# Attention heads of a two-layer trunk: probabilities one step earlier through TensorE, and the value product of each head by itself

**Profile.** One profiled execution on the slowest core, in us unless ns is written; L12 is line 12 of the kernel. 1 busy time (PEld: TensorE's weight loads), 2 busy tenths in 40 slices (PEclk: granted clock), 3 DMA queues, 4 the chain that ended last, 5 costly groups with the idle time before them and its releaser, 6 DMA issues.

```text
span 901.3 us, 12713 instructions
## 1 busy us (share of the span) xinstructions
PE 872.8 (97%) x5012; PEld 752.1 (83%) x5012; DVE 678.5 (75%) x1065; ACT 498.1 (55%) x724; POOL 28.1 (3%) x52
## 2 busy tenths in 40 slices
PE   8998999998999999999989999999899999999998
PEld 5888979987977888888868999998798778888886
DVE  6987999897797765774679968998769755763544
ACT  6555788465466434443473468955654844434431
POOL 1010000000000000000001100000000000000000
PEclk9999999999999999999999999999999999999999
DMA  9979835343645776787538974451264366555441
GB/s 373 425 305 393 305 121 191 137 172 133 257 187 185 282 263 250 262 309 270 202 124 345 372 269 157 146 212 70 94 280 148 140 229 232 188 185 187 166 161 47
DMA packets 29580, 197.72 MB, mean 219 GB/s; under 512 B 3537, under 2 KB 3793, under 8 KB 7506
## 3 DMA queue, kind: packets, MB, share of 16 engines
q1 hardware_dynamic: 23474, 154.83, 45.9%
q0 software_dynamic: 5760, 41.95, 12.4%
q10 hardware_dynamic: 288, 0.15, 0.1%
HBM read 195.86 MB, written 1.05 MB: 218 GB/s over the span
## 4 chain that ended last, share of the span: by engine, by line
PE 68%; DVE 21%; ACT 4%; DMA 4%; issue 3%; DVEq 0%; ACTq 0%; POOLq 0%
PE bank L582 14%; PE bank L584 14%; PE bank L583 14%; DVE w_lo L1377 8%; PE bank L543 5%; PE bank L545 5%; PE bank L544 5%; DMA raw<-in_slabs_dram 3%; DVE front L1384 2%; ACT w_hi L1006 2%; DVE score L1569 1%; PE bank L941 1%; DVE acc L1688 1%; DMA front<-in_ada_dram 1%; DVE x_t L1429 1%
## 5 line engine op out<-in xcount | busy, mean ns | idle before, releaser
L1377 DVE TENSOR_TENSOR w_lo<-raw,w_hi 128x2048 fp32r<-128x2048 f32 (+2 forms) x146 | 316.8, 2172 | 131.4 <-ACT w_hi L1006 129.8
L1006 ACT ACTIVATE w_hi<-raw 128x2048 fp32r<-128x2048 f32 (+2 forms) x146 | 264.2, 1810 | 150.3 <-PE bank L584 92.3
L582 PE MATMUL bank<-w_hi,h_hi 128*128 128x512 f32 x536 | 211.3, 394 | 7.5 <-DVE w_lo L1377 5.1
L584 PE MATMUL bank<-w_lo,h_hi 128*128 128x512 f32 x536 | 209.2, 390 | 0.0
L583 PE MATMUL bank<-w_hi,h_lo 128*128 128x512 f32 x536 | 208.9, 390 | 0.0
L582 PEld LDWEIGHTS bank<-w_hi,h_hi 128*128 128x128 f32 x536 | 100.6, 188 | 33.8 <-DVE w_lo L1377 7.0
L584 PEld LDWEIGHTS bank<-w_lo,h_hi 128*128 128x128 f32 x536 | 100.6, 188 | 21.4
L583 PEld LDWEIGHTS bank<-w_hi,h_lo 128*128 128x128 f32 x536 | 100.7, 188 | 20.2
L543 PE MATMUL bank<-h_hi,w_hi 128*128 128x256 f32 x384 | 111.6, 291 | 3.1 <-DVE w_lo L1377 3.0
L545 PE MATMUL bank<-h_hi,w_lo 128*128 128x256 f32 x384 | 108.6, 283 | 0.0
L544 PE MATMUL bank<-h_lo,w_hi 128*128 128x256 f32 x384 | 108.5, 283 | 0.0
(11 more groups left out here) (201 smaller groups left out, 1262.9 us busy)
## 6 DMA issues: line engine op xcount, KB each, us to landing
raw<-in_slabs_dram SPq DMA_DIRECT2D x124, 1024.0 KB, 4.9
front<-in_ada_dram POOLq DMA_DIRECT2D x29, 1024.0 KB, 6.6
acc<-in_ada_dram POOLq DMA_DIRECT2D x11, 1024.0 KB, 8.4
raw<-in_slabs_dram SPq DMA_DIRECT2D x16, 552.0 KB, 7.5
front<-in_ada_dram SPq DMA_DIRECT2D x5, 1024.0 KB, 12.3
raw<-in_slabs_dram SPq DMA_DIRECT2D x6, 768.0 KB, 6.7
proj<-in_ada_dram SPq DMA_DIRECT2D x2, 1024.0 KB, 12.2
x_t<-in_x_dram SPq DMA_DIRECT2D x2, 512.0 KB, 4.3
```

What stands on the lines that cost most here:

```text
L582: nc.tensor.matmul(o, hh, wh, start=first, stop=False)
L584: return nc.tensor.matmul(o, hh, wl, start=False, stop=final)
L1006: nc.scalar.activation(w_hi[:, n % RING, 0:w], raw[:, n % RING, 0:w], ACT.Copy).then_inc(hi_ready.sem, 1)
L1377: nc.vector.tensor_tensor(w_lo[:, n % RING, 0:w], raw[:, n % RING, 0:w], w_hi[:, n % RING, 0:w], ALU.subtract).then_inc(lo_ready.sem, 1)
```

**Timings so far.**

| what | value |
|---|---|
| median of 3 runs | 903.48 us (903.19 to 905.62) |
| the profiled execution | 903.48 us, its span 901.3 us |
| PE busy | 872.8 us (97%) |
| PE weight loads | 752.1 us (83%) |
| DVE busy | 678.5 us (75%) |
| ACT busy | 498.1 us (55%) |
| chain that ended last | PE 68%, DVE 21%, ACT 4%, DMA 4% |
| granted PE clock | 9 of 10 or more in all slices |

**Reference program.**

```python
s = jnp.einsum('bhqd,bhkd->bhqk', qi, k) * scale      # A; B and C also subtract slope * distance
s = jnp.where(kpos[None, :] <= qpos[:, None], s, -jnp.inf)
p = jax.nn.softmax(s, axis=-1)
out = jnp.einsum('bhqk,bhkd->bhqd', p, v)             # 64 columns for each head
...
g_a, g_b, g_c = jnp.split(jax.nn.sigmoid(gate_logits), 3, axis=-1)
merged = g_a * y_a + g_b * y_b + g_c * y_c
```

**Patch.** The lags are shortened. `turn_p` runs at step n for head n-2 (before n-3), the ACT copy of a transposed head likewise, and `normalize` for head n-1 (before n-2). `weigh_v` is issued for one head in each step from 3 on (before for a pair in every second step), with the two matmuls of that head one behind the other. ACT's `y_hi` of a pair moves from step 2·pair+6 to 2·pair+5, DVE's `y_lo` from 2·pair+7 to 2·pair+5. The loops end one step sooner. `p_sb` has 4 copies, `pt_sb` 2, the small vectors 2. The steps of the gate slabs, of `hi`, `lo`, the top keys and `ada_next` stay at the same n.

```diff
@@ TensorE
-                def weigh_v(pair):
-                    if pair == 0:
+                def weigh_v(n):
+                    kind, h = HEADS[n]
+                    at = {"a": P * h + A_NOPE, "b": C_BV + HD * h, "c": C_CV + HD * h}[kind]
+                    pair = n // 2
+                    if n == 0:
                         pe.wait_ge(gate_out.sem, gate_out.at(l, 8))
-                    if pair >= 2:
+                    if n % 2 == 0 and pair >= 2:
                         pe.wait_ge(y_lo_done.sem, y_lo_done.at(l, pair - 1))
-                    pe.wait_ge(pt_out.sem, pt_out.at(l, 2 * pair + 2))
...
-                    for e in range(2):
-                        nc.tensor.matmul(y[HD * e:HD * (e + 1), 0:T], proj[:, 0, at[e]:at[e] + HD],
-                                         pt_sb[(2 * pair + e) % 3][:, 0:T], start=True, stop=False,
...
-                    for e in range(2):
-                        nc.tensor.matmul(y[HD * e:HD * (e + 1), P:T], proj[:, 1, at[e]:at[e] + HD],
-                                         pt_sb[(2 * pair + e) % 3][:, T:T + P], start=False, stop=True,
...
+                    pe.wait_ge(pt_out.sem, pt_out.at(l, n + 1))
+                    r, y = HD * (n % 2), bank[2 + pair % 2]
+                    nc.tensor.matmul(y[r:r + HD, 0:T], proj[:, 0, at:at + HD], pt_sb[n % 2][:, 0:T],
+                                     start=True, stop=False, skip_group_check=True)
+                    nc.tensor.matmul(y[r:r + HD, P:T], proj[:, 1, at:at + HD],
+                                     pt_sb[n % 2][:, T:T + P], start=False, stop=True,
+                                     skip_group_check=True).then_inc(pv_done.sem, 1)
...
-                for n in range(NH + 4):
+                for n in range(NH + 3):
                     if 1 <= n < NH - 1:
                         scores(n + 1)
-                    if 3 <= n <= NH + 2:
-                        turn_p(n - 3)
-                    if n >= 5 and n % 2:
-                        weigh_v((n - 5) // 2)
+                    if 2 <= n <= NH + 1:
+                        turn_p(n - 2)
+                    if n >= 3:
+                        weigh_v(n - 3)
@@ ScalarE
-                for n in range(NH + 5):
+                for n in range(NH + 4):
...
-                    if 3 <= n <= NH + 2:
-                        m = n - 3
-                        act.wait_ge(p_tp.sem, p_tp.at(l, m + 1))
-                        if m >= 3:
-                            act.wait_ge(pv_done.sem, pv_done.at(l, m - 2))
-                        nc.scalar.activation(pt_sb[m % 3], bank[6 + m % 2][:, 0:P + T], ACT.Copy)\
+                    if 2 <= n <= NH + 1:
+                        act.wait_ge(p_tp.sem, p_tp.at(l, n - 1))
+                        if n >= 4:
+                            act.wait_ge(pv_done.sem, pv_done.at(l, n - 3))
+                        nc.scalar.activation(pt_sb[n % 2], bank[6 + n % 2][:, 0:P + T], ACT.Copy)\
...
-                    if n >= 6 and n % 2 == 0:
-                        pair = (n - 6) // 2
+                    if n >= 5 and n % 2:
+                        pair = (n - 5) // 2
@@ VectorE
-                    if n >= 5:
-                        dve.wait_ge(p_tp.sem, p_tp.at(l, n - 4))
+                    if n >= 4:
+                        dve.wait_ge(p_tp.sem, p_tp.at(l, n - 3))
...
-                for n in range(NH + 6):
+                for n in range(NH + 5):
...
-                    if 2 <= n <= NH + 1:
-                        normalize(n - 2)
-                    if n >= 7 and n % 2:
-                        pair = (n - 7) // 2
+                    if 1 <= n <= NH:
+                        normalize(n - 1)
+                    if 5 <= n < NH + 4 and n % 2:
+                        pair = (n - 5) // 2
```

More of the change, by code:

```diff
@@ L242, in build @@
         krss = small[:, 5:7]
-        negmax = [small[:, i:i + 2] for i in (10, 18, 48)]
-        rowsum = [small[:, i:i + 2] for i in (12, 20, 50)]
-        rinv = [small[:, i:i + 2] for i in (14, 22, 52)]
+        negmax = [small[:, 10 + 8 * i:12 + 8 * i] for i in range(2)]
+        rowsum = [small[:, 12 + 8 * i:14 + 8 * i] for i in range(2)]
+        rinv = [small[:, 14 + 8 * i:16 + 8 * i] for i in range(2)]
         top8 = small[:, 24:32]
@@ L262, in build @@
         relu_b = [acc[:, 1536 + 384 * i:1536 + 384 * (i + 1)] for i in range(4)]
-        p_sb = [acc[:, 384 * i:384 * (i + 1)] for i in range(5)]
-        pt_sb = [acc[:, 1920 + 384 * i:1920 + 384 * (i + 1)] for i in range(3)]
+        p_sb = [acc[:, 384 * i:384 * (i + 1)] for i in range(4)]
+        pt_sb = [acc[:, 2304 + 384 * i:2304 + 384 * (i + 1)] for i in range(2)]
         q_a = own[:, 0:1536]
@@ L819, in turn_p @@
                         last = nc.tensor.transpose(bank[6 + n % 2][:, j * P:(j + 1) * P],
-                                                   p_sb[n % 5][:, j * P:(j + 1) * P], ident)
+                                                   p_sb[n % 4][:, j * P:(j + 1) * P], ident)
                     last.then_inc(p_tp.sem, 1)
-                def weigh_v(pair):
-                    if pair == 0:
+                def weigh_v(n):
[3 more added lines that the diff above has]
+                    if n == 0:
@@ L836, in weigh_v @@
-                    for e in range(2):
-                        nc.tensor.matmul(y[HD * e:HD * (e + 1), 0:T], proj[:, 0, at[e]:at[e] + HD],
-                                         pt_sb[(2 * pair + e) % 3][:, 0:T], start=True, stop=False,
-                                         skip_group_check=True)
-                    for e in range(2):
-                        nc.tensor.matmul(y[HD * e:HD * (e + 1), P:T], proj[:, 1, at[e]:at[e] + HD],
-                                         pt_sb[(2 * pair + e) % 3][:, T:T + P], start=False, stop=True,
-                                         skip_group_check=True).then_inc(pv_done.sem, 1)
+                    pe.wait_ge(pt_out.sem, pt_out.at(l, n + 1))
@@ L1255, in expo @@
                     for t, (c0, c1) in enumerate(((0, P), (P, P + T))):
-                        nc.scalar.activation(p_sb[n % 5][:, c0:c1], p_sb[n % 5][:, c0:c1], ACT.Exp,
-                                             bias=negmax[n % 3][:, t:t + 1], scale=-1.0,
-                                             accum_out=rowsum[n % 3][:, t:t + 1]).then_inc(exped.sem, 1)
-                for n in range(NH + 5):
+                        nc.scalar.activation(p_sb[n % 4][:, c0:c1], p_sb[n % 4][:, c0:c1], ACT.Exp,
+                                             bias=negmax[n % 2][:, t:t + 1], scale=-1.0,
+                                             accum_out=rowsum[n % 2][:, t:t + 1]).then_inc(exped.sem, 1)
+                for n in range(NH + 4):
                     if n < NH:
@@ L1687, in scores_max @@
                         by = ss16[:, m:m + 1] if kind == "a" else -head_slope(kind, h)
-                        nc.vector.tensor_tensor_reduce(p_sb[n % 5][:, c0:c1], bank[4 + n % 2][:, c0:c1], mask[:, c0:c1],
-                                                       by, -NEG, ALU.add, ALU.min, negmax[n % 3][:, t:t + 1])\
+                        nc.vector.tensor_tensor_reduce(p_sb[n % 4][:, c0:c1], bank[4 + n % 2][:, c0:c1], mask[:, c0:c1],
+                                                       by, -NEG, ALU.add, ALU.min, negmax[n % 2][:, t:t + 1])\
                             .then_inc(ttr_done.sem, 1)
@@ L1693, in normalize @@
                     dve.wait_ge(exped.sem, exped.at(l, 2 * n + 2))
-                    link(nc.vector.reciprocal(rinv[n % 3], rowsum[n % 3]))
+                    link(nc.vector.reciprocal(rinv[n % 2], rowsum[n % 2]))
                     for t, (c0, c1) in enumerate(((0, P), (P, P + T))):
-                        ins = nc.vector.tensor_scalar(p_sb[n % 5][:, c0:c1], p_sb[n % 5][:, c0:c1],
-                                                      rinv[n % 3][:, t:t + 1], None, ALU.mult)
+                        ins = nc.vector.tensor_scalar(p_sb[n % 4][:, c0:c1], p_sb[n % 4][:, c0:c1],
+                                                      rinv[n % 2][:, t:t + 1], None, ALU.mult)
                     ins.then_inc(p_ready.sem, 1)
-                for n in range(NH + 6):
+                for n in range(NH + 5):
                     if n < NH:
                         scores_max(n)
-                    if 2 <= n <= NH + 1:
-                        normalize(n - 2)
-                    if n >= 7 and n % 2:
-                        pair = (n - 7) // 2
+                    if 1 <= n <= NH:
+                        normalize(n - 1)
+                    if 5 <= n < NH + 4 and n % 2:
+                        pair = (n - 5) // 2
                         dve.wait_ge(y_hi_done.sem, y_hi_done.at(l, pair + 1))
```

**After the run.** Run time went up by 1.6%.

The changed kernel takes 919.19 us in the median (918.55 to 920.02), against 903.34 before (902.78 to 905.62); the ratio is 1.0165, 95% interval [1.0152, 1.0176]. That is 15.85 us slower, where 16.0 were forecast.

What follows compares the result with a forecast made beforehand. PE, busy 97% of the span, was taken as the bound, with DVE close to balance in the attention stages. Losses of 8.4 us in layer 0 and 7.6 in layer 1 sum to 16.0: 903.5 + 16.0 = 919.5 us, range 911 to 924.

Steps and rivals of the forecast that it cites:

- The single product at 0.80 us: Value products on PE: one head alone costs 0.80 us, as much as a pair before.
- the way in: PE entering half-width work: transposes take 0.43 us instead of 0.25 when a value product follows, 0.18 more.
- The walk: Step-by-step path through both attention stages: layer 0 loses 8.4 us, layer 1 7.6; 62%.
- the 6.4: PE's added time per layer: 8 more value-product slots of 0.80 us.
- the paired starts: L837 records start two at 179.46, two at 179.72: even and odd head run together, so 0.80 us is one head's time.
- The rule of parallel tiles: Skill text on TensorE: different array tiles can load weights and multiply in parallel; taken to support 0.80 us per head.
- The drain: Skill text: a tiling-mode change drains TensorE; such blocks go from 8 to 16 per layer, cost alone unknown.
- The wait of `y_lo`: DVE waits for ACT's y_hi: odd steps 3.77 us instead of 2.64; step 5 makes scores_max(6) 3.8 late.
- The first rival (half price): Each single value product on PE costs only 0.40 us: 914.7 us; chance 12%.
- The second (only PE counts): The y_lo wait is hidden; PE's 6.4 us per layer less 1.2 absorbed by idle time: 913.9 us; chance 12%.
- The third (1.0 per block): TensorE's tiling blocks cost 1.0 us each, 2.4 us more in all: 921.9 us; chance 8%.
- The other side: Shorter pipeline removes waits and adds no work, at best 896 us; chance 6%, half of it about equal.

Runs made afterwards that it cites:

- e8: Kernel before with value products one head per step (head n-4 from step 4 on), lags, buffers, y_hi and y_lo as before: 912.12 us.
- e1: Kernel before with, inside a pair, both matmuls of the even head ahead of both of the odd head: 904.35 us.
- e4: Changed kernel with DVE's y_lo one step later than ACT's y_hi (step 2*pair+6): 911.95 us.
- e6: Changed kernel with y_lo(0) in step 5 issued after lo and the top keys instead of ahead of them: 913.54 us.
- e9: Kernel before with only turn_p, the copy out of PSUM and normalize a step earlier; pairs, y_hi, y_lo and buffers as before: 906.23 us.
- e3: Changed kernel with value products back in pairs, heads n-4 and n-3 in even steps: 922.1 us.
- e2: Kernel before with only DVE's y_lo moved into the step of ACT's y_hi (2*pair+6): 918.69 us.
- e5: Changed kernel with products in pairs in even steps and y_lo a step behind y_hi: 911.86 us.
- e7: Kernel before with the gate half of step 15 issued ahead of the value product that waits for ACT's copy: 903.4 us.
- e10: e3 with five matmuls into a free bank added in PE's step 6, output read by nobody: 920.9 us.
- e12: Kernel before with only layer 0's two ada_next moved from steps 15 and 17 to 17 and 18: 903.41 us.

**Why the prediction was right, and where its steps were off.**

- **The single product at 0.80 us.** Measured 0.80. PE's busy time grew by 7.3 us per stage, where 6.4 were counted, that is by 0.91 for each of the 8 added products (7.2 in e8, 0.90 each). The rest is the way in: transposes take 183.55 - 183.13 = 0.42 us when a product follows and 0.25 to 0.34 otherwise. The walk has this in its steps, the 6.4 leaves it out. That the paired starts came from the order of the four instructions, as I then assumed for e1, was wrong; for the price it made no difference, since single heads have other work between them. The rule of parallel tiles in the Trainium skill, "TensorEngine Tiling (Array Packing)", "Key Properties", is the better account: in e1 too the two halves ran side by side. The drain it names at a change of mode is not seen by itself; what there is of it lies in these 0.1 to 0.2 us on the way in.
- **The wait of `y_lo`.** An odd step was forecast at 3.77 us and took 3.77. Step 5 was forecast to bring `scores_max(6)` 3.8 us late, at 22.7 us of the stage; it came at 189.53 - 166.97 = 22.56.
- **The walk.** Stages were forecast 8.4 and 7.6 us longer and became 8.0 and 7.3 longer; layer 1, at 60.74 us, lies just under the 61 to 62 that the prediction had named. `scores_max(11)` came 206.26 - 166.97 = 39.29 us into the stage (forecast 204.57 - 165.17 = 39.40), the product of head 12 at 50.89 (forecast 216.14 - 165.17 = 50.97), so most of the excess of 0.3 to 0.4 lies in the tail. That 16.0 and 15.85 agree to 0.15 us is in part luck: the stages grew by 15.3, and the median of the kernel before alone lies between 903.3 and 904.0 in the sets of executions on record.
- **What the walk did not say.** It runs along DVE to step 12 and so seems to give the `y_lo` chain most of the loss. By e8 and e4 the single products alone cost 9.0 us and `y_lo` on top of them 6.3: two bounds of nearly the same height, of which removing one uncovers the other. The first rival (half price) falls with the 0.80 and e8. The second (only PE counts) would give 913.9, and e8, which comes nearest to that case, took 912.1; it falls with e4 and e6, which show `y_lo` to cost besides. The third (1.0 per block) was not far off for PE's busy time, with 0.91, but the way in was in the walk already, and the way out is within the 0.80 measured.
- **The other side.** It rested on shorter lags that cost nothing and unchanged work. e9 shows that the lags by themselves save 0.5 us in a stage at full clock, though that kernel as a whole is 2.7 us slower by the fall in its other stage; and in the changed kernel the work was not unchanged.
- **The clock.** The prediction took the granted clock as fixed at 1.00. In the changed kernel's stages it was, with no wait of PE above 1.23 us. That is luck as far as the prediction goes, as it never asked: had the change kept the pairs, the clock would have made it slower still (e3). No number of the sum was wrong for it, but the clock is part of why my expectations for e2, e3, e5, e7 and e9 missed.

**What to carry to other kernels.**

Where two small matmuls write different halves of the output partitions, keep them next to each other in TensorE's list: apart, each costs the time of both (0.80 us here). Being next to each other is not enough if the second has to wait for its input. The last two products of the changed kernel's layer 1 stand so, but the second waits for ACT's copy (L1265), which ends at 671.6, and together they take 672.44 - 671.00 = 1.44 us (timelines of PE and of ACT):

```profile
671.00 0.65 PE L834 MATMUL bank<-acc,proj 128*64 128x256 f32 x2
671.48 0.38 PE L836 MATMUL bank<-acc,proj 128*64 128x128 f32 x2
671.65 0.65 PE L834 MATMUL bank<-acc,proj 128*64 128x256 f32 x2
672.13 0.38 PE L836 MATMUL bank<-acc,proj 128*64 128x128 f32 x2
672.44 0.39 PE L542 MATMUL bank<-h_hi,w_hi 128*128 128x256 f32 x1
```

```profile
671.11 0.49 ACT L1265 ACTIVATE acc<-bank 128x384 f32<-128x384 f32 x1 [0.78 <-PE bank L818]
```

In a schedule written out by hand, look for the steps in which an engine is late with a big item, and let no in-order neighbour wait there for something queued behind that item: one subtraction ahead of `lo` in step 5 cost 4 us. Independent work belongs ahead of the instruction that waits, and after each such move read the granted clock again, since a gap moved elsewhere may be followed by a fall to half.

**What the runs showed of the hardware that I had not expected.**

- Matmuls that write different halves of the output partitions need not start in the order of the program: with both matmuls of one head ahead of those of the other, their first matmuls still ran together (two in flight at 178.78 in e1), ahead of the second ones at 179.27, and the pair took 0.81 us instead of the 1.2 to 1.4 expected.
- In the attention stages of these profiles the waits of PE between 2.83 and 3.62 us (e2, e3, e7, e9, e10) all came with a granted clock of 0.50 for 3.4 or 6.8 us, which began around the end of the wait or up to 1.1 us before it. Shorter waits did so only sometimes: it fell after 1.89 us in e1 and in e10's layer 1, 1.51 in e2, 1.38 and 1.40 in e5, and 0.56 and 1.07 in e10's layer 0. It stayed at 1.00 after 1.90 us in the kernel before and in e12, after 2.35 and 2.52 in e2, and after the same 0.56 and 1.07 in e10's layer 1. So the length of one wait does not decide it.
- The kernel before loses by this as well in part of its executions: of the 64 timed beside these runs, 39 had a mean granted clock of 0.999 or more and a median of 903.1 us, the other 25 a median of 905.2.
- So less work can be slower. In layer 0 PE is busy for 56.01 us in e3, some of it at half clock, against 57.48 in the changed kernel, and the stage takes 65.72 us against 62.04. In layer 1 it is busy for 53.48 against 57.40, and the stages are equal, 60.67 and 60.74.
